# ScalarE's weight split between the last exponentials, and the conv swish split on VectorE

## The chip, the cores and the metric
One of the eight cores of one Trainium2 chip runs the kernel. The metric is the device time in microseconds of one execution. TensorE (PE) multiplies, ScalarE (ACT) applies functions and casts, VectorE (DVE) and GpSimd (POOL) do elementwise work, and SyncE (SP) issues the DMAs. All of them work at the same time and meet at semaphores.

## The reference, cut to what matters
A hybrid encoder layer on 256 tokens of width 1024, all in float32:
```
proj = x @ w_in                                   # 48 blocks of 128 columns
conv_u, q, k, v, gates = split(proj)
h = a * sigmoid(gate)                             # a, gate: halves of conv_u
h = depthwise_conv_31(h) + b_dw
conv_out = silu(layer_norm(h) * g + b) @ w_conv   # swish: the change touches it
p = softmax(q k^T / sqrt(128) - slope * dist, with a sink per head)   # 8 heads
attn_out = (p @ v) @ w_attn
mixed = (g_conv * conv_out + g_attn * attn_out) @ w_out
x1 = layer_norm(alpha * x + mixed)
out = layer_norm(alpha * x1 + moe(x1))            # 32 experts, two per token
```

## The kernel before, in words
The mixing part is a loop over 72 weight blocks b, written out on every engine: 48 of w_in (numbers 0 to 47), 8 of the attention projection (48 to 55, B_ATTN), 8 of the conv projection (56 to 63, B_CONV) and 8 of w_out (64 to 71, B_OUT). Products are made in the type fp32r, which keeps fewer bits than float32, so each operand is split into a high part (a cast) and a low part (what is left), and TensorE adds three products: high by high, high by low and low by high. For one block and 256 tokens that is 8 tiles k of 3 matmuls, 24 in all (L1250 to L1252).

A weight block goes through four stages. SP loads it into one of four buffers raw (L408). ScalarE casts it in two halves of 512 columns into one of two buffers w_hi (split_hi, L567). GpSimd subtracts to make w_lo (split_lo, L502). TensorE multiplies. ScalarE may write the first half of w_hi for block b once TensorE is through the first half of block b-2 (half_done), the second half once block b-2 is done (block_done). SP may load block b once the low parts of block b-4 are made.

Each engine runs its own list in a fixed order. ScalarE's in iteration b is: split_hi(b); the exponentials of two heads when b is 32 to 35 (L602), and at 35 the exponential of the sinks; in odd iterations evacuate(q) with q = (b-3)/2, which empties the bank of blocks 2q and 2q+1; from 36 on the scaling of the probabilities of head b-36 (normalize, L609), from 39 on the copy of a turned head (copy_pT), from 40 on the high part of an attention result. VectorE's list holds the taps of the depthwise convolution (L813), the scores (L906), the denominators at 36, the mean and variance of the conv norm, and the gating of the projections. The conv norm ends with `scale()`, which multiplies acc by 1/std. Then ScalarE applies the swish with scale and bias, in iterations 53, 54 and 55 for tiles 0 to 2, 3 to 5, 6 and 7 (conv_silu): once into x_hi as fp32r (L629), and once into acc as float32 (L630). VectorE, in iteration 55, makes x_lo = acc - x_hi for the eight tiles (L982). Block 56, the first of the conv projection, takes tile k when c_lo_done has counted k+1. Between blocks 55 and 56 TensorE writes two banks for later use (L1375).

The mean of the conv norm is made by TensorE (average, L1340) after block 44, from a sum that VectorE delivers with `summed` (L843).

Of the kernel before, what the change touches and what calls it, by code (L numbers as in the profile page):

```python
# [9 lines left out]
ALU = mybir.AluOpType  # L10
# [59 lines left out]
B_SILU = 53  # L70

# [84 lines left out]
def encoder_kernel(nc, xT, x, consts, dists, chan, rows, w_in, w_attn, w_conv, w_out, ln1, ln2, w_router,  # L156
                   w_gate_up, w_down, out):
    with ExitStack() as ctx:
# [151 lines left out]
        std_done, scaled, silu_done, c_lo_done = (sem(n) for n in ("std_done", "scaled", "silu_done", "c_lo_done"))  # L310
# [246 lines left out]
        def _(act):  # L557
            def split_hi(b):
                act.wait_ge(raw_loaded[b % RAW], 16 * (b // RAW + 1))
                n = splits_before(b)  # L560
                for h in range(2):
                    m = slice(h * HALF, (h + 1) * HALF)
                    if n >= SPLIT and h == 0:
                        act.wait_ge(half_done, n - SPLIT + 1)
                    elif n >= SPLIT:
                        act.wait_ge(block_done, split_block(n - SPLIT) + 1)
                    nc.scalar.copy(w_hi[:, n % SPLIT, m], raw[:, b % RAW, m]).then_inc(w_hi_done, 1)  # L567
# [54 lines left out]
            def conv_silu(tiles):  # L622

                act.wait_ge(x_lo_done, 2)
                act.wait_ge(block_done, N_IN)
                for i in tiles:
                    act.wait_ge(scaled, i // 2 + 1)
                    g, c = par[:, A_LNG + i:A_LNG + i + 1], par[:, A_LNB + i:A_LNB + i + 1]
                    nc.scalar.activation(x_hi[:, i, :], acc[:, i, :], ACT.Silu, scale=g, bias=c)  # L629
                    nc.scalar.activation(acc[:, i, :], acc[:, i, :], ACT.Silu, scale=g, bias=c).then_inc(silu_done, 1)  # L630
# [4 lines left out]
            for b in range(N_BLOCKS):  # L635
                if b not in NATIVE:
                    split_hi(b)
                if 32 <= b <= 35:
                    for h in (2 * (b - 32), 2 * (b - 32) + 1):
                        exponentials(h)  # L640
                    if b == 35:
# [146 lines left out]
        def _(dve):  # L788
# [149 lines left out]

            for c in range(2):
# [4 lines left out]
            for b in range(N_BLOCKS):  # L944
# [32 lines left out]
                if b == B_VAR + 3:  # L977
                    scale()
                if b == B_SILU + 2:
                    for i in range(KT):  # L980
                        dve.wait_ge(silu_done, i + 1)
                        nc.vector.tensor_tensor(x_lo[:, i, :], acc[:, i, :], x_hi[:, i, :].bitcast(F32),  # L982
                                                ALU.subtract).then_inc(c_lo_done, 1)
# [669 lines left out]
```

## Time and profile before
| | |
|---|---|
| median of 3 runs | 487.08 us (486.75 to 487.19) |
| the profiled execution | 486.77 us, its span (first to last instruction) 484.6 us |
| granted TensorE clock, mean | 0.992 |
| mixing part, up to the end of block 71 | about 236 us |
| the rest: norm, router, experts, last norm | about 248 us |

Times in the rows are microseconds from the start of the span. In a timeline row the first number is the start, the second the length, xN says that N instructions were merged, and a bracket names the idle time of the engine before it and what ended it. Matmuls are pipelined: one lasts 0.28 us, the next begins 0.12 us after it.

### The profile page before, as it was taken

Reading aid. Unit: us, or ns where it says so; the run is one execution under the profiler, and the core shown is the slowest. Engines: PE = TensorE matmul, PEld = TensorE weight load, DVE = VectorE, ACT = ScalarE, POOL = GpSimd, SP = SyncE. Lnnn points to the kernel's source line nnn. Section 1 sums busy time; section 2 is a strip of 40 time slices with the busy share of each in tenths; the row PEclk is TensorE's granted clock in tenths of the full one; section 3 lists DMA queues with packets and bytes.
Section 4 is the critical chain, followed back from the end, with each engine's and each line's share of the span. In section 5 each row is a group of like instructions: output and inputs, shape, how many; then the busy total and the mean of one; then the engine's idle time right before and its main releaser. Section 6 shows DMA issues by size and latency. Waiting matters only on the chain.

```text
span 484.6 us, 7686 instructions
## 1 busy us (share of the span) xinstructions
PE 467.1 (96%) x2816; PEld 329.7 (68%) x2816; DVE 245.6 (51%) x536; ACT 202.4 (42%) x447; POOL 223.2 (46%) x187
## 2 busy tenths in 40 slices
PE   8999999999999999999998999999999999999991
PEld 6999999888999999998884464443334444444431
DVE  2079999759997546560469442222222222222116
ACT  3544455488775687454425241212122222222212
POOL 2898989855866778999235321110001111111002
PEclk9999999999999999999999999999999999999996
DMA  8799989532533354557974999999999999999922
GB/s 291 257 355 378 354 284 360 193 131 88 194 131 121 121 168 156 199 174 277 428 292 164 395 419 381 427 422 421 420 422 421 422 420 422 421 421 421 421 97 88
DMA packets 26370, 145.13 MB, mean 299 GB/s; under 512 B 3040, under 2 KB 3296, under 8 KB 13792
## 3 DMA queue, kind: packets, MB, share of 16 engines
q1 hardware_dynamic: 26336, 144.67, 75.9%
q8 instruction: 23, 0.38, 0.3%
q14 instruction: 11, 0.09, 0.1%
HBM read 143.61 MB, written 1.05 MB: 298 GB/s over the span
## 4 chain that ended last, share of the span: by engine, by line
PE 86%; DVE 6%; ACT 3%; DMA 2%; issue 1%; SPq 1%; POOL 1%; DVEq 0%; ACTq 0%
PE bank L1498 21%; PE bank L1250 13%; PE bank L1252 13%; PE bank L1251 13%; PE bank L1533 12%; PE bank L1548 3%; PE bank L1549 3%; DMA raw<-in_w_in 2%; PE bank L1328 1%; PE bank L1306 1%; PE bank L1522 1%; DVE info L1137 1%; POOL w_lo L502 1%; PE bank L1472 1%; PE bank L1473 1%
## 5 line engine op out<-in xcount | busy, mean ns | idle before, releaser
L502 POOL TENSOR_TENSOR w_lo<-raw,w_hi 128x512 fp32r<-128x512 f32 x140 | 183.1, 1326 | 46.8 <-ACT w_hi L567 43.3
L567 ACT CAST w_hi<-raw 128x512 fp32r<-128x512 f32 x140 | 85.2, 620 | 80.1 <-PE bank L1252 75.6
L1250 PE MATMUL bank<-x_hi,w_hi 128*128 128x256 f32 x400 | 115.4, 289 | 1.3 <-POOL w_lo L502 1.3
L1252 PE MATMUL bank<-x_hi,w_lo 128*128 128x256 f32 x400 | 113.1, 283 | 0.0
L1251 PE MATMUL bank<-x_lo,w_hi 128*128 128x256 f32 x400 | 113.1, 283 | 0.0
L813 DVE SCALAR_TENSOR_TENSOR bank<-slots,par,bank 128x256 f32<-128x256 f32 x232 | 92.3, 481 | 0.2
L528 POOL COPY raw<-gates 128x512 f32 x28 | 19.8, 706 | 153.1 <-PE bank L1498 134.6
L1498 PE MATMUL bank<-slots,raw 128*64 128x512 f32 x320 | 84.5, 592 | 0.0
L1250 PEld LDWEIGHTS bank<-x_hi,w_hi 128*128 128x128 f32 x400 | 76.6, 192 | 2.0 <-issue 1.3
L1251 PEld LDWEIGHTS bank<-x_lo,w_hi 128*128 128x128 f32 x400 | 76.7, 192 | 0.3
L1252 PEld LDWEIGHTS bank<-x_hi,w_lo 128*128 128x128 f32 x400 | 76.7, 192 | 0.0
L1533 PE MATMUL bank<-slots,kT 128*64 128x512 f32 x256 | 58.5, 598 | 0.4 <-ACT kT L723 0.4
L1498 PEld LDWEIGHTS bank<-slots,raw 128*64 128x64 f32 x320 | 27.5, 137 | 44.8 <-issue 44.4
L1162 DVE SCALAR_TENSOR_TENSOR pT<-pT,kT,bank 128x256 f32<-128x256 f32 x16 | 7.7, 481 | 89.6 <-ACT pT L717 89.6
L1176 DVE TENSOR_TENSOR w_lo<-bank,w_hi 128x512 fp32r<-128x512 f32 x32 | 22.1, 691 | 57.2 <-ACT w_hi L730 57.2
L717 ACT ACTIVATE pT<-bank 128x256 f32<-128x256 f32 x16 | 6.1, 384 | 94.2 <-PE bank L1498 94.2
L1533 PEld LDWEIGHTS bank<-slots,kT 128*64 128x64 f32 x256 | 17.2, 136 | 28.3 <-issue 28.1
L730 ACT CAST w_hi<-bank 128x512 fp32r<-128x512 f32 x32 | 18.8, 586 | 36.8 <-PE bank L1533 36.8
L1548 PE MATMUL bank<-w_hi,w_lo 128*128 128x512 f32 x64 | 28.2, 440 | 1.2 <-DVE gates L1183 0.9
L1498 PE MATMUL bank<-spare,raw 128*64 128x512 f32 x64 | 28.1, 592 | 0.0
L1498 PE MATMUL bank<-extra,raw 128*64 128x512 f32 x64 | 28.1, 592 | 0.0
L1498 PE MATMUL bank<-late,raw 128*64 128x512 f32 x64 | 28.1, 592 | 0.0
(213 smaller groups left out, 657.1 us busy)
## 6 DMA issues: line engine op xcount, KB each, us to landing
slots<-in_w_gate_up SPq DMA_DIRECT2D x40, 1024.0 KB, 13.2
slots<-in_w_down SPq DMA_DIRECT2D x32, 1024.0 KB, 13.8
raw<-in_w_in SPq DMA_DIRECT2D x48, 512.0 KB, 4.3
extra<-in_w_gate_up SPq DMA_DIRECT2D x8, 1024.0 KB, 13.2
spare<-in_w_gate_up SPq DMA_DIRECT2D x8, 1024.0 KB, 16.1
late<-in_w_gate_up SPq DMA_DIRECT2D x8, 1024.0 KB, 16.3
raw<-in_w_attn SPq DMA_DIRECT2D x8, 512.0 KB, 3.2
raw<-in_w_conv SPq DMA_DIRECT2D x8, 512.0 KB, 3.3
```

What stands on the lines that cost most here:

```text
L502: nc.gpsimd.tensor_tensor(w_lo[:, n % SPLIT, m], raw[:, b % RAW, m], w_hi[:, n % SPLIT, m].bitcast(F32), ALU.subtract).then_inc(w_lo_done, 1)
L528: ins = nc.gpsimd.tensor_copy(xg[u][:, :, j * WIN:(j + 1) * WIN], xgT[:, :, bass.ds(at, WIN)])
L567: nc.scalar.copy(w_hi[:, n % SPLIT, m], raw[:, b % RAW, m]).then_inc(w_hi_done, 1)
L730: nc.scalar.copy(y_hi[:, c * HALF:(c + 1) * HALF], y_bank[c][:]).then_inc(y_hi_done, 1)
L813: ins = nc.vector.scalar_tensor_tensor(dst, h_pad[:, i, tap:tap + SEQ], w, so_far, ALU.mult, ALU.add)
L1176: nc.vector.tensor_tensor(y_lo[:, n], y_bank[c][:], y_hi[:, n].bitcast(F32), ALU.subtract).then_inc(y_lo_done, 1)
L1250: mm(dst, ah, bh, start=first, stop=False, **kw)
L1251: mm(dst, ah, bl, start=False, stop=False, **kw)
L1252: return mm(dst, al, bh, start=False, stop=last, **kw)
L1498: ins = mm(gu_bank[j * WIN:(j + 1) * WIN, :], xg[u][:, k, j * WIN:(j + 1) * WIN], weights(j, k // (KT // 2), k % (KT // 2) == 0)[:, n], st ...
L1533: ins = mm(y_bank[c][j * WIN:(j + 1) * WIN, :], hT[:, k, j * WIN:(j + 1) * WIN], w[:, k, c * HALF:(c + 1) * HALF], start=(k == 0), stop=(k ...
L1548: mm(dst, s, y_hi[:, n], start=False, stop=False, skip_group_check=True)
```

## The change
Two things are edited.

First, ScalarE no longer casts block 36 (LAST_EXP + 1) in iteration 36. It casts its first half between the exponentials of head 6 and head 7 in iteration 35, and its second half behind head 7, ahead of the exponential of the sinks. `split_hi` gets an argument for the halves.

Second, ScalarE applies the swish once per tile, into acc. VectorE makes the high part: in iteration 54 for tiles 0 to 3 and in iteration 55 for tiles 4 to 7 it copies acc to x_hi (a cast to fp32r), waits for that copy by a new semaphore c_hi_done, and subtracts to make x_lo. The wait that x_hi may be overwritten (block_done at N_IN) moves from ScalarE to VectorE.

```diff
+LAST_EXP = 35
...
-            def split_hi(b):
+            def split_hi(b, halves=(0, 1)):
                 act.wait_ge(raw_loaded[b % RAW], 16 * (b // RAW + 1))
                 n = splits_before(b)
-                for h in range(2):
+                for h in halves:
...
             def conv_silu(tiles):
 
-                act.wait_ge(x_lo_done, 2)
-                act.wait_ge(block_done, N_IN)
                 for i in tiles:
                     act.wait_ge(scaled, i // 2 + 1)
                     g, c = par[:, A_LNG + i:A_LNG + i + 1], par[:, A_LNB + i:A_LNB + i + 1]
-                    nc.scalar.activation(x_hi[:, i, :], acc[:, i, :], ACT.Silu, scale=g, bias=c)
                     nc.scalar.activation(acc[:, i, :], acc[:, i, :], ACT.Silu, scale=g, bias=c).then_inc(silu_done, 1)
...
-                if b not in NATIVE:
+                if b not in NATIVE and b != LAST_EXP + 1:
                     split_hi(b)
-                if 32 <= b <= 35:
-                    for h in (2 * (b - 32), 2 * (b - 32) + 1):
-                        exponentials(h)
-                    if b == 35:
+                if 32 <= b <= LAST_EXP:
+                    h = 2 * (b - 32)
+                    exponentials(h)
+                    if b == LAST_EXP:
+                        split_hi(b + 1, (0,))
+                    exponentials(h + 1)
+                    if b == LAST_EXP:
+                        split_hi(b + 1, (1,))
                         act.wait_ge(sink_in, 1)
...
+            def split_conv(tiles):
+
+                for i in tiles:
+                    dve.wait_ge(silu_done, i + 1)
+                    nc.vector.tensor_copy(x_hi[:, i, :], acc[:, i, :]).then_inc(c_hi_done, 1)
+                    dve.wait_ge(c_hi_done, i + 1)
+                    nc.vector.tensor_tensor(x_lo[:, i, :], acc[:, i, :], x_hi[:, i, :].bitcast(F32),
+                                            ALU.subtract).then_inc(c_lo_done, 1)
...
+                if b == B_SILU + 1:
+                    dve.wait_ge(block_done, N_IN)
+                    split_conv(range(0, 4))
                 if b == B_SILU + 2:
-                    for i in range(KT):
-                        dve.wait_ge(silu_done, i + 1)
-                        nc.vector.tensor_tensor(x_lo[:, i, :], acc[:, i, :], x_hi[:, i, :].bitcast(F32),
-                                                ALU.subtract).then_inc(c_lo_done, 1)
+                    split_conv(range(4, KT))
```

## Rows read from the trace of the kernel before

**Rows 1.** The page's first part: busy us (share of the span) xinstructions.
```profile
PE 467.1 (96%) x2816; PEld 329.7 (68%) x2816; DVE 245.6 (51%) x536; ACT 202.4 (42%) x447; POOL 223.2 (46%) x187
```

**Rows 2.** Who waited for whom, PE: us in total, times, longest.
```profile
PE bank L1250 <- POOL w_lo L502: 2.3, 4, 1.1
```

**Rows 3.** Timeline of PE around the start of block 36.
```profile
118.18 0.28 PE L1252 MATMUL bank<-x_hi,w_lo 128*128 128x256 f32 x1
119.60 0.35 PE L1250 MATMUL bank<-x_hi,w_hi 128*128 128x256 f32 x1 [1.14 <-POOL w_lo L502]
119.80 0.28 PE L1251 MATMUL bank<-x_lo,w_hi 128*128 128x256 f32 x1
```

**Rows 4.** Timeline of PE: end of block 54, starts of blocks 55 and 56.
```profile
186.77 0.28 PE L1252 MATMUL bank<-a_hi,w_lo 128*128 128x256 f32 x1
187.77 0.39 PE L1250 MATMUL bank<-a_hi,w_hi 128*128 128x256 f32 x1 [0.72 <-POOL w_lo L502]
...
191.22 0.28 PE L1250 MATMUL bank<-x_hi,w_hi 128*128 128x256 f32 x1
```

**Rows 5.** Windows: us, busy of PE, PEld, DVE, ACT, POOL, PEclk, DMA, GB/s.
```profile
190.00:214.00 24.00, 24.00 (x201) 23.91 (x200) 12.41 (x15) 11.41 (x20) 23.55 (x18) 1.00 0.58 188
```

**Rows 6.** Timeline of ACT: first exponential of head 6, casts of blocks 36, 37.
```profile
113.27 0.51 ACT L602 ACTIVATE slots<-slots,small 128x256 f32<-128x256 f32 x1
...
117.49 1.14 ACT L567 CAST w_hi<-raw 128x512 fp32r<-128x512 f32 x2
...
119.33 1.13 ACT L567 CAST w_hi<-raw 128x512 fp32r<-128x512 f32 x2
```

**Rows 7.** Timeline of POOL: low parts from block 36 on.
```profile
118.19 10.06 POOL L502 TENSOR_TENSOR w_lo<-raw,w_hi 128x512 fp32r<-128x512 f32 x8 [3.45 <-ACT w_hi L567]
```

**Rows 8.** Timeline of DVE: taps of iterations 34 and 35, last sum.
```profile
112.14 5.58 DVE L813 SCALAR_TENSOR_TENSOR bank<-slots,par,bank 128x256 f32<-128x256 f32 x14
...
152.22 0.69 DVE L843 TENSOR_TENSOR sig<-bank,slots 128x512 f32<-128x512 f32 x1
```

**Rows 9.** Timeline of PE: the mean of the conv norm.
```profile
155.08 1.03 PE L1340 MATMUL bank<-sig,mean_ones 128*128 128x256 f32 x4
```

**Rows 10.** Timeline of ACT: the two swishes of tile 0.
```profile
178.52 0.60 ACT L629 ACTIVATE x_hi<-slots,par 128x256 fp32r<-128x256 f32 x1
179.02 0.59 ACT L630 ACTIVATE slots<-slots,par 128x256 f32<-128x256 f32 x1
```

**Rows 11.** Timeline of POOL: one half of block 53, first half of 55.
```profile
180.50 1.31 POOL L502 TENSOR_TENSOR w_lo<-raw,w_hi 128x512 fp32r<-128x512 f32 x1
...
186.17 1.55 POOL L502 TENSOR_TENSOR w_lo<-raw,w_hi 128x512 fp32r<-128x512 f32 x1 [1.44 <-ACT w_hi L567]
```

**Rows 12.** Timeline of DVE: five of the eight conv subtractions.
```profile
185.16 1.09 DVE L982 TENSOR_TENSOR x_lo<-slots,x_hi 128x256 fp32r<-128x256 f32 x3
...
186.50 1.50 DVE L982 TENSOR_TENSOR x_lo<-slots,x_hi 128x256 fp32r<-128x256 f32 x1
187.92 1.51 DVE L982 TENSOR_TENSOR x_lo<-slots,x_hi 128x256 fp32r<-128x256 f32 x1
```

**Rows 13.** Timeline of DVE in the router and expert stages.
```profile
260.13 2.40 DVE L1137 CAST info<-weights 128x4 fp32r<-128x4 f32 x2
...
265.51 2.02 DVE L1169 TENSOR_SCALAR w_lo<-con,kT 128x256 fp32r<-128x256 f32 x1
267.45 2.57 DVE L1132 TENSOR_TENSOR gat<-con,rt 128x256 fp32r<-128x256 f32 x1
...
286.12 0.34 DVE L1169 TENSOR_SCALAR w_lo<-con,kT 128x256 fp32r<-128x256 f32 x1
...
299.95 0.41 DVE L1132 TENSOR_TENSOR gat<-con,rt 128x256 fp32r<-128x256 f32 x1
```

**Rows 14.** Timeline of POOL in the same stage.
```profile
259.95 5.12 POOL L517 TENSOR_TENSOR xt<-xt,gates 128x1024 f32<-128x1024 f32 x2 [12.99 <-DVE starts L1123]
265.04 4.70 POOL L520 TENSOR_TENSOR xt<-xt,gates 128x1024 f32<-128x1024 f32 x2
```

More of the change, by code:

```diff
@@ L309, in encoder_kernel @@
         summed, squares_summed = sem("summed"), sem("squares_summed")
-        std_done, scaled, silu_done, c_lo_done = (sem(n) for n in ("std_done", "scaled", "silu_done", "c_lo_done"))
+        std_done, scaled, silu_done = (sem(n) for n in ("std_done", "scaled", "silu_done"))
+        c_hi_done, c_lo_done = sem("c_hi_done"), sem("c_lo_done")
         dve_step = sem("dve_step")
```

## The prediction
> **What bounds the kernel now.** I read the page's first part, then the list of who waited for whom, then the timelines of TensorE (PE), ScalarE (ACT), GpSimd (POOL) and VectorE (DVE) around the two edits, and last the windows behind them. PE is busy 96% of the span [rows 1], so what an edit is worth is the PE idle time that it removes or makes. PE's waits on POOL for a weight block are four, 2.3 us together [rows 2], and two of them lie where the edits are. The first is before block 36. The last matmul of block 35 begins at 118.18, matmuls begin 0.12 apart, so block 36 could begin at 118.30; it begins at 119.60, and its second matmul 0.20 later [rows 3]. Cost 1.30 + 0.08 of restart = 1.38 us. The second is before block 55: 186.77 + 0.12 = 186.89 was possible, 187.77 came [rows 4], cost 0.88 + 0.08 = 0.96. A block is 24 matmuls, 2.87 us. Behind them PE is busy for all 24 us of the window from 190 to 214 [rows 5], and everything later is paced by PE or fed by semaphores that move with it; a PE shift is handed on whole. What is to be seen: the total on offer is small (about 2.3 us), so a new wait of the same size decides the sign.
>
> **Part 1, the exponentials.** In iteration 35 ACT runs the exponentials of heads 6 and 7 from 113.27 and comes to the two casts of block 36 at 117.49, to those of block 37 at 119.33, without a pause between [rows 6]. POOL had been idle 3.45 us before 118.19, since 114.74 [rows 7]. After: cast 36 first half at 114.26 (two exponentials of 0.49 behind 113.27), its input condition (half of block 34 done) holds at 114.2; exponentials of head 7; second half at 115.77 (block 34 done at 115.6). POOL begins at about 114.95 and has both low halves by 117.8. Block 36 begins at 118.30, saving 1.38. But no ACT work is removed: the two casts (2 x 0.52) only change places with head 7, the sink exponential, the table load and the gate sigmoids, so ACT reaches block 37 at 119.33 as before. Its first low half is ready at 119.33 + 0.62 + 0.08 + 1.28 + 0.13 = 121.44, and PE wants it at 118.30 + 2.87 = 121.17: a new wait of 0.27 + 0.08. What is late next is thus this block. Sum of part 1: 1.38 - 0.35 = **1.03 us gained**. Bounds: 0.6 if block 37 comes 0.4 later, 1.38 if it does not wait.
>
> What is delayed costs nothing: the sink exponential ends near 116.5 and VectorE asks for it only after its 14 taps, at 117.7 [rows 8]; the gate sigmoids end near 118.7, and block 38 (125 us) is the first to need their bank. The next place where a fixed amount of work could eat the gain is the mean: VectorE's last sum is at 152.22 [rows 8], done at 152.9, and PE takes it at 155.08 [rows 9]; after a shift of 1.03 a slack of 1.1 is left. No DMA is moved past another; SP waits on w_lo_done, which comes earlier.
>
> **Part 2, what is removed.** Each of eight tiles loses one of two swishes, 0.60 long and 0.49 apart [rows 10], 3.9 us of ACT. The two ACT waits before them had long been satisfied; they move to VectorE and are satisfied there too (block 47 ended near 165). ACT then casts block 54 at 180.0 and 181.4, and block 55 at 183.4 instead of 185.49; POOL, which had idled 1.4 us before 186.17 [rows 11], delivers the first half of 55 in time. That removes the 0.96.
>
> **Part 2, what is added.** On VectorE eight copies 128x256 f32 to fp32r, SBUF to SBUF, each followed by a wait for that copy and then the subtraction. The trace has no such copy. Nearest rows: a TENSOR_SCALAR of the same shape and types took 0.34 at 286.12 [rows 13]. A subtraction alone takes 0.42, three run in 1.09 [rows 12]. So a free tile costs 0.34 + 0.04 + 0.34 to 0.42, about 0.75 us, and eight are 6 us: hidden, since VectorE idles there. That is the lower bound of the cost, zero for PE.
>
> The upper bound is contention with POOL. The last subtractions of before took 1.50 and 1.51, begin 1.42 apart [rows 12], and did so just when POOL was running without a break, its own instruction stretched to 1.55 from 1.25 (eight in 10.06, rows 7) [rows 7, 11]: one VectorE instruction gets in per POOL instruction and makes POOL 0.2 later. The copy is of the kind that is held as well: small casts of SBUF to fp32r that began at 260.13 took 2.40 for the two, the TENSOR_SCALAR at 265.51 took 2.02, the two-input one behind it at 267.45 took 2.57 [rows 13], against POOL instructions of 2.4 to 2.6 in the same place [rows 14]. The last pair also shows that POOL takes its turn between two queued VectorE instructions. So I price copy and subtraction at one POOL instruction each while POOL has work, about 1.38 and 1.45, not 0.75 for both.
>
> On this the Trainium skill speaks against the change: SBUF — State Buffer, "Who interferes with whom", says that a VectorE copy or cast between SBUF tensors can run in a mode that takes the port pair shared with GpSimd, as an exclusive lock for the whole instruction. The rows agree (2.40 us for two casts of four elements). By that rule the sum is the slower one below; if a copy with its single input were free of it, the sum would be the faster one.
>
> POOL will have no breaks: it is late from 176.7 on and, with ACT ahead, always finds a cast ready. Interleaving, in the clock of before: VectorE issues copy 0 at 179.5, during the POOL instruction that ends about 180.5 (the next is at 180.50 [rows 11]). From there each turn is one POOL instruction: copy 0 at 180.5, subtraction 0 at 181.9, copy 1 183.35, sub 1 184.75, copy 2 186.2, sub 2 187.6, copy 3 189.05, sub 3 190.45, then the gating of a bank (0.7, not held), copy 4 191.9, sub 4 193.3, copy 5 194.75. POOL has then done block 57 and the first half of 58 and runs dry, because 58's second half needs PE to finish block 56. The rest is free: sub 5 done at 195.5, tile 6 196.25, tile 7 196.97. PE reaches block 56 at 191.22 [rows 4] less 0.96 = 190.26. Tiles 0 to 3 are in time (tile 3 at 190.7, wanted at 191.3); tile 4 is wanted at 191.7 and is there at 193.6, tile 7 at 197.0. Block 56 ends at 197.0 + 0.1 + 0.4 = 197.5. Before it ended at 191.22 + 2.87 = 194.1. So part 2, its gain of 0.96 included, **costs 3.4 us**. Behind the waiting copies stand the two attention gatings; PE needs their banks only in blocks 58 and 60, after 200, so they cost nothing. PE's following blocks find their weights ready. The refill queue on SP that waits for the last swish stands behind work that comes far later, at 223.
>
> **Sum.** +3.4 - 1.03 = +2.4 us. The profiled execution is 484.6 of span, 486.77 in time; the median of the runs is 487.08, 0.3 more. Span 487.0, time 489.2, and for the median 487.08 + 2.4 = **489.5 us**.
>
> **Rivals.**
> *Faster: the copy is not held.* Then only subtractions take turns, copy i+1 runs inside a POOL instruction, the eighth tile is done near 190.9, before its use at 192.8, and PE does not wait. Gain 1.03 + 0.96 = 2.0, 485.1 us. For it: taps with one SBUF tensor input go at 0.40 apart (14 in 5.58) while POOL works [rows 8]. Against: the casts and the TENSOR_SCALAR of [rows 13]. It decides once tile 7 is done by about 194. Chance 0.17.
> *Near nothing: copy and subtraction pass in one gap.* For it: at 299.95 a two-input instruction followed a held one directly and took 0.41 [rows 13]. Against: there POOL's next instruction came with a gap, at 267.45 without one it went first, and here a semaphore wait stands between. A tile then costs about 1.65, tile 7 at 194, PE stalls some 1.2, net -0.8: 486.3. Chance 0.09.
> *Part 1 does nothing* because block 37 takes the wait wholly. It would need ACT 1 us later at 119.33; it only adds 1 us to each case (490.5 in the likeliest). Chance 0.03.
> *Slower still: TensorE's clock.* PE would be idle about 4 of 7 us in block 56. The granted clock is 1.00 in the window shown [rows 5], where PE has no gap; no row shows it with such gaps here. If it fell to the lower level for two blocks, 2.9 us each more at most: up to 495. Chance 0.04.
> *The forecast*, 0.67. Its own range: turns of 1.30 to 1.55 us instead of 1.42, ten of them, are -1.2 to +1.3, and one more held copy is 1.2: 488.2 to 491.2.
>
> **Numbers.** A difference under 0.2% (1 us) can hardly be told from none by this measurement. Faster than 486.1: 0.17 and a third of the second rival, 0.20. Within: the rest of it and the low tail of the forecast, 0.08. Slower than 488.05: 0.72. The range must reach the faster case to leave out no more than 2 in 10: 484.9 to 491.2.
>
> **What would show it.** Part 1: no PE idle time at block 36, some 0.2 to 0.4 us at block 37; the cast of 36 right behind head 6. Part 2: no wait at block 55; the copies on VectorE 1.3 to 1.5 us each for tiles 1 to 4 and near 0.34 for the last; PE idle 3.5 to 4.5 us in block 56, released by VectorE's subtraction; POOL's instructions 1.4 to 1.5. I am wrong if the copies take 0.3 to 0.4 throughout, or if POOL pauses between blocks 53 and 57 so that several tiles slip through.

## The result and the profile after

The changed kernel takes 492.31 us (median of 5 runs, 489.7 to 494.67) against 486.84 us beside it (5 runs, 486.75 to 487.19). The ratio is 1.0089, with a 95% interval of 1.0068 to 1.0109: slower, by 4.3 us by the ratio and by 5.5 by the medians, where +2.4 was forecast. By the ratio (1.0089 x 486.84 = 491.2) the time lies at the upper edge of the range; the median itself is above it. The profiled execution is the slowest of the five, 494.67 us with a span of 492.8, so it shows a loss of 8.2 us of span, more than the typical run has.

The page of the changed kernel, its first part and the granted clock in 40 slices; both stand against [rows 1] and the clock in [rows 5]:

```profile
PE 474.2 (96%) x2816; PEld 333.4 (68%) x2816; DVE 256.4 (52%) x544; ACT 198.8 (40%) x439; POOL 223.5 (45%) x187
...
PEclk9999999999999999999999799999999999999996
```

PE runs the same 2816 matmuls and is busy 7.1 us longer [rows 1]. Waits don't count as busy, so matmuls themselves have become slower somewhere, and the 7 in the clock row (slice 23, about 271 to 283 us) says where to look besides the place of the edit.

Who waited for whom, PE of the changed kernel (us in total, times, longest):

```profile
PE bank L1262 <- DVE x_lo L948: 2.5, 2, 1.4
PE bank L1534 <- DVE pT L1174: 1.7, 1, 1.7
...
PE bank L1262 <- POOL w_lo L504: 0.2, 1, 0.2
```

Of the 2.3 us of waits for POOL in [rows 2], 0.2 is left. VectorE's subtraction is the new releaser at the top.

**Part 1.** Timeline of ScalarE after (start, us, engine, line, operation), against [rows 6]:

```profile
114.97 0.51 ACT L604 ACTIVATE slots<-slots,small 128x256 f32<-128x256 f32 x1
...
115.97 0.60 ACT L569 CAST w_hi<-raw 128x512 fp32r<-128x512 f32 x1
...
117.47 0.60 ACT L569 CAST w_hi<-raw 128x512 fp32r<-128x512 f32 x1
...
121.03 1.13 ACT L569 CAST w_hi<-raw 128x512 fp32r<-128x512 f32 x2
```

and of TensorE, against [rows 3]:

```profile
119.88 0.28 PE L1264 MATMUL bank<-x_hi,w_lo 128*128 128x256 f32 x1
120.00 0.28 PE L1262 MATMUL bank<-x_hi,w_hi 128*128 128x256 f32 x1
...
122.76 0.28 PE L1264 MATMUL bank<-x_hi,w_lo 128*128 128x256 f32 x1
123.09 0.39 PE L1262 MATMUL bank<-x_hi,w_hi 128*128 128x256 f32 x1
123.31 0.28 PE L1263 MATMUL bank<-x_lo,w_hi 128*128 128x256 f32 x1
```

The two casts stand between and behind the exponentials. Block 36 follows block 35 at 0.12, with no wait. ScalarE comes to block 37 at 121.03, 6.06 us behind its first exponential, exactly as in [rows 6] (119.33 - 113.27), so block 37 is late: 123.09 instead of 122.88, and its second matmul 0.22 later instead of 0.12. Cost 0.21 + 0.10 = 0.31; forecast 0.35.

**Part 2.** Timeline of VectorE after, against [rows 12]:

```profile
180.10 1.23 DVE L946 CAST x_hi<-slots 128x256 fp32r<-128x256 f32 x1
181.37 1.40 DVE L948 TENSOR_TENSOR x_lo<-slots,x_hi 128x256 fp32r<-128x256 f32 x1
182.69 1.38 DVE L946 CAST x_hi<-slots 128x256 fp32r<-128x256 f32 x1
184.11 1.41 DVE L948 TENSOR_TENSOR x_lo<-slots,x_hi 128x256 fp32r<-128x256 f32 x1
...
191.53 0.78 DVE L946 CAST x_hi<-slots 128x256 fp32r<-128x256 f32 x1
192.35 1.37 DVE L948 TENSOR_TENSOR x_lo<-slots,x_hi 128x256 fp32r<-128x256 f32 x1
193.64 1.36 DVE L946 CAST x_hi<-slots 128x256 fp32r<-128x256 f32 x1
195.04 0.42 DVE L948 TENSOR_TENSOR x_lo<-slots,x_hi 128x256 fp32r<-128x256 f32 x1
195.38 0.28 DVE L946 CAST x_hi<-slots 128x256 fp32r<-128x256 f32 x1
```

of GpSimd, whose thirteen halves run without a break, 1.34 us each:

```profile
177.38 17.48 POOL L504 TENSOR_TENSOR w_lo<-raw,w_hi 128x512 fp32r<-128x512 f32 x13 [2.51 <-ACT w_hi L569]
198.59 1.29 POOL L504 TENSOR_TENSOR w_lo<-raw,w_hi 128x512 fp32r<-128x512 f32 x1 [3.73 <-ACT w_hi L569]
```

and of TensorE in block 56 (in brackets: idle before, releaser), against [rows 4]:

```profile
190.88 0.28 PE L1262 MATMUL bank<-x_hi,w_hi 128*128 128x256 f32 x1
...
193.87 0.36 PE L1262 MATMUL bank<-x_hi,w_hi 128*128 128x256 f32 x1 [1.41 <-DVE x_lo L948]
...
195.52 0.58 PE L1262 MATMUL bank<-x_hi,w_hi 128*128 128x256 f32 x1 [1.06 <-DVE x_lo L948]
```

One VectorE instruction gets in for each of POOL's. Copy and subtraction take a turn each until POOL runs dry at 194.86; from then on a copy takes 0.28 and a subtraction 0.42. Tiles 4 and 5 come too late. Block 55 no longer waits: its matmuls go at 0.12.

Windows of the changed kernel (us, busy of PE, PEld, DVE, ACT, POOL with counts, granted clock, DMA share, GB/s):

```profile
194.00:196.00 2.00, 0.94 (x5) 0.73 (x6) 1.93 (x4) 0.00 (x0) 0.85 (x1) 0.80 0.73 248
196.00:198.00 2.00, 2.00 (x11) 2.00 (x11) 1.36 (x4) 0.11 (x1) 0.00 (x0) 0.50 0.04 14
198.00:200.00 2.00, 2.00 (x17) 2.00 (x16) 0.00 (x0) 0.75 (x2) 1.29 (x1) 0.85 0.00 0
...
268.00:271.00 3.00, 1.28 (x8) 1.04 (x6) 3.00 (x4) 1.07 (x7) 3.00 (x2) 0.88 0.98 410
271.00:274.00 3.00, 2.67 (x7) 0.93 (x9) 3.00 (x2) 1.05 (x6) 3.00 (x2) 0.50 1.03 429
274.00:277.00 3.00, 3.00 (x10) 1.05 (x8) 1.66 (x4) 0.58 (x1) 0.87 (x2) 0.50 0.87 358
```

Behind the two waits the clock is granted at 0.50, which is the lower level, 1.2 GHz of 2.4, and PE gets through 11 matmuls in 2 us instead of 17. The same comes at 271 to 277, 75 us behind the edit, after a PE gap of 1.72 us before `turn_h`.

**Where the time went.** The stretches between the same matmuls of PE, in us, from the timelines of the profiled executions (labels as in the experiments):

| stretch | before | after | e1 | e2 | e3 | e4 | e9 | e10 | e11 |
|---|---|---|---|---|---|---|---|---|---|
| start to first three-product matmul | 13.4 | 15.6 | 15.4 | 15.6 | 13.4 | 15.2 | 15.3 | 15.3 | 13.4 |
| first scores to first `turn_p` (part 1) | 31.0 | 29.9 | 29.9 | 31.0 | 29.9 | 29.9 | 29.9 | 31.0 | 29.9 |
| first `turn_p` to the writes before block 56 (wait at 55) | 65.3 | 64.3 | 65.3 | 64.3 | 64.3 | 64.3 | 64.3 | 65.3 | 64.3 |
| these writes to block 64 | 23.5 | 28.1 | 23.5 | 27.4 | 23.8 | 25.3 | 27.4 | 23.5 | 23.8 |
| of that, block 56 | 2.86 | 6.77 | 2.86 | 6.42 | 2.86 | 4.36 | 6.44 | 2.86 | 2.86 |
| of that, block 63 | 2.88 | 3.19 | 2.88 | 3.19 | 3.19 | 3.19 | 3.19 | 2.88 | 3.19 |
| blocks 64 to 66 | 8.25 | 8.59 | 8.25 | 8.54 | 8.58 | 8.54 | 8.55 | 8.24 | 8.55 |
| first `turn_h` to the sorted gather | 11.5 | 14.4 | 12.9 | 11.5 | 12.8 | 11.5 | 11.4 | 11.4 | 11.5 |
| last matmul to the end of the span | 9.8 | 10.3 | 9.8 | 10.3 | 10.3 | 9.8 | 10.3 | 9.8 | 10.3 |
| span | 484.6 | 492.8 | 486.5 | 490.3 | 485.3 | 486.1 | 488.7 | 486.1 | 484.4 |

In the profiled execution: part 1 -1.1, wait at block 55 -1.0, the writes to block 64 +4.6, blocks 64 to 66 +0.3, the stretch behind `turn_h` +2.9, the end +0.5, the start +2.1. These sum to +8.3, against 8.2 of span; the rest is in small differences of other stretches. The stretch behind `turn_h`, the end and the start lie far from both edits, so the experiments had to say which of them belong to the change. Block 63, blocks 64 to 66 and the end are longer by 0.3, 0.3 and 0.5 in the columns with part 2 (e4, which has half of it, keeps the end of before), and not in the three without it (before, e1, e10).

### The profile page after: what moved, and what is told of

It is laid out like the page before. It is cut to its first block, busy times and chain, and to the rows that moved or that the text cites. A ratio compares the mean times of both kernels' runs of the same rounds, so it can differ in the third digit from the quotient of the medians.

```text
span 492.8 us, 7685 instructions
## 1 busy us (share of the span) xinstructions
PE 474.2 (96%) x2816; PEld 333.4 (68%) x2816; DVE 256.4 (52%) x544; ACT 198.8 (40%) x439; POOL 223.5 (45%) x187
## 3 DMA queue, kind: packets, MB, share of 16 engines
HBM read 143.61 MB, written 1.05 MB: 294 GB/s over the span
## 4 chain that ended last, share of the span: by engine, by line
PE 86%; DVE 9%; ACT 2%; issue 1%; DMA 1%; POOL 0%; SPq 0%; DVEq 0%
PE bank L1510 21%; PE bank L1545 12%; PE bank L1262 12%; PE bank L1264 12%; PE bank L1263 12%; PE bank L1560 3%; PE bank L1561 3%; PE bank L1284 2%; DVE x_hi L946 1%; PE bank L1340 1%; PE bank L1318 1%; DVE x_lo L948 1%; DMA raw<-in_w_in 1%; PE bank L1534 1%; DVE info L1149 1%
## 5 line engine op out<-in xcount | busy, mean ns | idle before, releaser
L1262 PE MATMUL bank<-x_hi,w_hi 128*128 128x256 f32 x400 | 116.6, 292 | 2.5 <-DVE x_lo L948 2.5
L1545 PE MATMUL bank<-slots,kT 128*64 128x512 f32 x256 | 61.2, 623 | 0.3 <-ACT kT L726 0.3
L1510 PE MATMUL bank<-spare,raw 128*64 128x512 f32 x64 | 28.1, 593 | 0.0
L1510 PE MATMUL bank<-late,raw 128*64 128x512 f32 x64 | 28.1, 592 | 0.0
L1510 PE MATMUL bank<-extra,raw 128*64 128x512 f32 x64 | 28.1, 592 | 0.0
## 6 DMA issues: line engine op xcount, KB each, us to landing
slots<-in_w_down SPq DMA_DIRECT2D x32, 1024.0 KB, 14.4
```

The source lines that it names most:

```text
L1262: mm(dst, ah, bh, start=first, stop=False, **kw)
L1510: ins = mm(gu_bank[j * WIN:(j + 1) * WIN, :], xg[u][:, k, j * WIN:(j + 1) * WIN], weights(j, k // (KT // 2), k % (KT // 2) == 0)[:, n], st ...
L1545: ins = mm(y_bank[c][j * WIN:(j + 1) * WIN, :], hT[:, k, j * WIN:(j + 1) * WIN], w[:, k, c * HALF:(c + 1) * HALF], start=(k == 0), stop=(k ...
```

## Experiments

Beside the later runs the kernel before took 488.2 to 488.4 in the median (single runs from 486.7 to 489.9, and one of 2682.67 that is left out of the ratios) instead of 486.84, so a ratio is to be read before a time, and the stretches of the profiles before both.

**e1: part 1 alone.** The changed kernel with the swish as before.

```diff
 conv_silu (ScalarE)
+                act.wait_ge(x_lo_done, 2)
+                act.wait_ge(block_done, N_IN)
...
+                    nc.scalar.activation(x_hi[:, i, :], acc[:, i, :], ACT.Silu, scale=g, bias=c)
                     nc.scalar.activation(acc[:, i, :], acc[:, i, :], ACT.Silu, scale=g, bias=c).then_inc(silu_done, 1)
...
 VectorE, iteration 55
-                    split_conv(range(4, KT))
+                    for i in range(KT):
+                        dve.wait_ge(silu_done, i + 1)
+                        nc.vector.tensor_tensor(x_lo[:, i, :], acc[:, i, :], x_hi[:, i, :].bitcast(F32),
+                                                ALU.subtract).then_inc(c_lo_done, 1)
 and in iteration 54
-                if b == B_SILU + 1:
-                    dve.wait_ge(block_done, N_IN)
-                    split_conv(range(0, 4))
```

> Part 1 alone: ScalarE casts block 36 between the last exponentials, the conv swish is split as in the kernel before. Theory (the whole loss lies in part 2): the 1.38 us before block 36 go, a new wait of 0.3 to 0.4 us appears before block 37, sum -1.0 us, about 485.8 us, and the granted clock stays at its upper level through the mixing part. Rival (part 1 costs too, by moving table load and gate sigmoids 1 us later): no gain or a loss, 486.8 us or more. Rival on the clock: any shift in time can bring the fall of the clock at the start of the expert stage, then single executions stand 3 us above the others.

Measured 488.6 us (12 runs, 485.69 to 488.88), ratio 0.9999 [0.9981, 1.0017]. No difference can be told in the time: three runs lie at 485.7 to 486.2, nine at 488.5 to 488.9. The stretch of part 1 is 1.1 shorter (29.9 for 31.0), block 37 waits as in the changed kernel, and the wait before block 55 is still there:

```profile
188.19 0.39 PE L1265 MATMUL bank<-a_hi,w_hi 128*128 128x256 f32 x1 [0.71 <-POOL w_lo L504]
```

What hid the gain in this profile is the start (+2.0) and the stretch behind `turn_h` (+1.4), where no line differs from before.

**e2: part 2 alone.** The exponentials and the casts of block 36 in the old order.

```diff
-                if b not in NATIVE and b != LAST_EXP + 1:
+                if b not in NATIVE:
                     split_hi(b)
...
-                    if b == LAST_EXP:
-                        split_hi(b + 1, (0,))
...
-                        split_hi(b + 1, (1,))
```

> Part 2 alone: exponentials as before, VectorE makes the high part of the swish. Theory (copies and subtractions each wait for a GpSimd instruction): copies of tiles 0 to 5 last 1.2 to 1.4 us, TensorE idles 3.5 to 4 us in block 56, block 56 ends 3.5 to 4.5 us later than before, and TensorE's clock falls behind these gaps; 490 to 491 us where the clock falls once, about 3 us more in executions where it falls again at the start of the expert stage. Rival (the two parts only hurt together): about 487 us.

Measured 492.39 us (6 runs, 490.38 to 493.06), ratio 1.0076 [1.0052, 1.0099]. The loss is part 2's. Its timeline and window of TensorE:

```profile
194.93 0.36 PE L1258 MATMUL bank<-x_hi,w_hi 128*128 128x256 f32 x1 [1.42 <-DVE x_lo L944]
196.57 0.39 PE L1258 MATMUL bank<-x_hi,w_hi 128*128 128x256 f32 x1 [1.05 <-DVE x_lo L944]
```
```profile
190.00:200.00 10.00, 7.46 (x54) 6.56 (x53) 8.27 (x12) 2.48 (x4) 6.66 (x6) 1.00 0.45 157
```

Here the clock stayed at 1.00, and block 56 lasts 6.42 instead of 2.86: the stall costs 3.6. With the 0.3 of block 63 the writes come to block 64 in 27.4, 3.9 more than before. The changed kernel's 28.1 is this and 0.8 of clock.

**e3: both parts, the swish written to PSUM.** If the copies are held by GpSimd, they must be free once their operands are not all in SBUF. ScalarE writes the swish to banks 3, 4 and 7 (two tiles each, then bank 3 again), and VectorE waits for a pair of tiles.

```diff
+        def silu_at(i):
+            return (bank[3], bank[4], bank[7], bank[3])[i // 2][:, (i % 2) * SEQ:(i % 2 + 1) * SEQ]
...
-                    act.wait_ge(scaled, i // 2 + 1)
+                    act.wait_ge(scaled, KT // 2 if i in (4, 5) else i // 2 + 1)
+                    if i >= 6:
+                        act.wait_ge(c_lo_done, 2)
...
-                    nc.scalar.activation(acc[:, i, :], acc[:, i, :], ACT.Silu, scale=g, bias=c).then_inc(silu_done, 1)
+                    nc.scalar.activation(silu_at(i), acc[:, i, :], ACT.Silu, scale=g, bias=c).then_inc(silu_done, 1)
...
-                    dve.wait_ge(silu_done, i + 1)
-                    nc.vector.tensor_copy(x_hi[:, i, :], acc[:, i, :]).then_inc(c_hi_done, 1)
+                    dve.wait_ge(silu_done, i // 2 * 2 + 2)
+                    nc.vector.tensor_copy(x_hi[:, i, :], silu_at(i)).then_inc(c_hi_done, 1)
                     dve.wait_ge(c_hi_done, i + 1)
-                    nc.vector.tensor_tensor(x_lo[:, i, :], acc[:, i, :], x_hi[:, i, :].bitcast(F32),
+                    nc.vector.tensor_tensor(x_lo[:, i, :], silu_at(i), x_hi[:, i, :].bitcast(F32),
```

> Both parts, but ScalarE writes the swish into three PSUM banks (3, 4 and 7, two tiles each, the first used twice), and VectorE copies and subtracts from there, so that neither of its instructions has two SBUF inputs or is a copy from SBUF to SBUF. Same number of VectorE instructions, same waits. Theory of the shared access: each copy and each subtraction lasts about 0.42 us although GpSimd works, all eight tiles are done near 188.5 us, no wait in block 56 nor at block 55, no fall of the clock near 195; -2.0 us, 484.8 us. Rival (eight more instructions with a wait between are what costs, or ScalarE running ahead): still 489 us or more.

Measured 487.28 us (12 runs, 485.65 to 488.72), ratio 0.9986 [0.9969, 1.0003]. Timelines of VectorE and of GpSimd:

```profile
178.68 0.42 DVE L952 CAST x_hi<-bank 128x256 fp32r<-128x256 f32 x1
179.13 0.43 DVE L954 TENSOR_TENSOR x_lo<-bank,x_hi 128x256 fp32r<-128x256 f32 x1
...
186.64 0.43 DVE L954 TENSOR_TENSOR x_lo<-bank,x_hi 128x256 fp32r<-128x256 f32 x1
```
```profile
175.74 15.23 POOL L508 TENSOR_TENSOR w_lo<-raw,w_hi 128x512 fp32r<-128x512 f32 x12 [2.51 <-ACT w_hi L573]
```

GpSimd works without a break, 1.27 each, and neither copy nor subtraction is held. Tile 7 is there at 187.1, PE does not wait in block 56 or 55, and the writes come 1.9 us earlier than before (188.8 for 190.7). Block 56 lasts 2.86, as before. In block 63 0.3 is lost: there PE's weight load waits for GpSimd, and GpSimd has stood idle ahead of it, where in the kernel before it works from 190.56 to 211.88 without a break.

```profile
199.03 5.52 POOL L508 TENSOR_TENSOR w_lo<-raw,w_hi 128x512 fp32r<-128x512 f32 x4 [1.85 <-ACT w_hi L573]
```
```profile
211.03 0.19 PEld L1268 LDWEIGHTS bank<-x_hi,w_hi 128*128 128x128 f32 x1 [0.21 <-POOL w_lo L508]
```

ScalarE's cast that GpSimd waits for stands behind a cast into `a_hi`, and that one waits for a gating multiplication of VectorE, which takes 1.81 us here and 0.98 before. No run changes this multiplication alone, so this chain is read from the timelines and not shown. Behind `turn_h` 1.3 is given back (12.8 for 11.5); the clock in 262 to 271 is 0.81. The time is level with the kernel before beside it, and the expected 484.8 us was missed.

**e4: half of it.** VectorE copies tiles 0 to 3 only, ScalarE applies the swish twice for tiles 4 to 7.

```diff
+                    if i >= 4:
+                        act.wait_ge(x_lo_done, 2)
+                        act.wait_ge(block_done, N_IN)
+                        nc.scalar.activation(x_hi[:, i, :], acc[:, i, :], ACT.Silu, scale=g, bias=c)
...
-                    nc.vector.tensor_copy(x_hi[:, i, :], acc[:, i, :]).then_inc(c_hi_done, 1)
-                    dve.wait_ge(c_hi_done, i + 1)
+                    if i < 4:
+                        nc.vector.tensor_copy(x_hi[:, i, :], acc[:, i, :]).then_inc(c_hi_done, 1)
+                        dve.wait_ge(c_hi_done, i + 1)
```

> Both parts, but VectorE makes the high part of tiles 0 to 3 only; ScalarE makes it for tiles 4 to 7 by a second swish, as in the kernel before. Four copies are left. Theory (one GpSimd instruction of 1.4 us per held VectorE instruction): the subtractions of tiles 4 to 7 come one turn apart, the eighth tile near 195.5 us, 1.5 us earlier than with eight copies; TensorE idles about 2 us in block 56, net +0.5 to +1.5 us, 487.5 to 488.5 us. Rival (the loss comes from the first tiles or from the clock alone): as with eight copies, 490 us or more.

Measured 488.24 us (12 runs, 486.56 to 489.41), ratio 0.9994 [0.9979, 1.0009]. The stall shrinks with the number of held instructions: block 56 is 1.5 us longer than before, with all eight copies 3.6. Of the expected net loss of 0.5 to 1.5 us nothing shows in the ratio. Where POOL pauses, single ones slip through. VectorE:

```profile
185.08 0.28 DVE L951 CAST x_hi<-slots 128x256 fp32r<-128x256 f32 x1
185.40 1.47 DVE L953 TENSOR_TENSOR x_lo<-slots,x_hi 128x256 fp32r<-128x256 f32 x1
186.79 1.38 DVE L951 CAST x_hi<-slots 128x256 fp32r<-128x256 f32 x1
188.20 0.43 DVE L953 TENSOR_TENSOR x_lo<-slots,x_hi 128x256 fp32r<-128x256 f32 x1
```

**e5: the changed kernel, PE kept busy in block 56.** Unread matmuls before tiles 4 and 5; is the rest of the loss the clock?

```diff
                     if tile_ready is not None:
+                        if b == B_CONV and k in (4, 5):
+                            for _ in range(8 if k == 4 else 6):
+                                mm(bank[7][:, 0:SEQ], ones[:], iota[:, 0:SEQ], start=True, stop=True)
                         pe.wait_ge(tile_ready, k + 1)
```

> The changed kernel with 8 and 6 unread matmuls of 256 columns put before the waits for tiles 4 and 5 in block 56, where TensorE only waits. Nothing else is changed. Theory (about 3.8 us of waiting for the tiles, and on top of it a fall of the clock that costs 0.8 us where it comes): granted clock 1.00 from 190 to 200, block 56 ends about as late as in the part-2-alone run (3.8 us of wait, no fall), 0 to 1 us faster than the changed kernel. Rival (the fall of the clock is the main loss): 3 us faster or more, near 488 us.

Measured 493.23 us (4 runs, 492.97 to 494.68), ratio 1.0116 [1.0082, 1.0149]. A miss by its size: fourteen such matmuls are 28 records of 0.22, 3.6 and 2.7 us, longer than the waits that they should fill. Block 56 lasts 8.9 us instead of the changed kernel's 6.8. The clock stayed at 1.00 from 190 to 200, but what it costs can't be read from a run that adds more than it saves.

```profile
190.80 3.62 PE L1281 MATMUL bank<-con,ones 128*128 128x256 f32 x16
...
194.61 2.75 PE L1281 MATMUL bank<-con,ones 128*128 128x256 f32 x12
```

**e8: the changed kernel again**, unedited, beside e5 to e7.

> The changed kernel once more, beside the others on one chip. Copies of 1.2 to 1.4 us for tiles 0 to 5 again, stall in block 56 of 3.8 to 4.7 us; 490 to 494 us, where the spread comes from TensorE's clock at three places: the first 4 us of matmuls, block 56, and the start of the expert stage.

Measured 491.64 us (7 runs, 490.36 to 493.88), ratio 1.0072 [1.0051, 1.0094]. The waits repeat to a hundredth (1.41 and 1.05). The clock does not: in the windows 196 to 198 and 198 to 200 it is 0.68 and 0.50 (0.50 and 0.85 in the first profile), in 271 to 277 0.63 and 0.80 (0.50 and 0.50), and the stretch behind `turn_h` is 13.0 instead of 14.4. This profile also has a wait that no other profile has, far ahead of part 1:

```profile
88.01 0.39 PE L1262 MATMUL bank<-x_hi,w_hi 128*128 128x256 f32 x1 [1.94 <-POOL w_lo L504]
```

A weight load came late; ScalarE had waited 5.03 us for it until 86.00. So the clock is the larger part of the scatter between these profiles, but not all of it.

**e6: before, with POOL's work in the expert stage held back.** The casts of [rows 13] stand in front of PE's gap at `turn_h` and are held by POOL [rows 14]; are they what PE waits for?

```diff
             pool.wait_ge(load_known, 1)
+            pool.wait_ge(gat_built, 3)
             pool.wait_ge(x1_turned, 2 * TT)
```

> The kernel before with one wait added on GpSimd: its four long multiplications and additions of xt begin only when VectorE has built the gather matrix of the third pair (gat_built at 3), so not while VectorE casts into info and builds the matrices. Theory (the same blocking as in the conv stage): the casts that took 2.4 us take 0.25, TensorE's gap of 1.7 us before the first turn of h shrinks to below 0.6, no fall of the clock at the start of the expert stage; 1 to 1.5 us faster than before. Rival (the casts are slow by themselves, or GpSimd's later end delays the sorted copies by as much): no gain.

Measured 488.5 us (12 runs, 486.75 to 489.83), ratio 1.0009 [0.9991, 1.0026]. The expected gain did not come. VectorE:

```profile
260.13 0.22 DVE L1138 CAST info<-weights 128x4 fp32r<-128x4 f32 x2
...
265.11 0.48 DVE L1163 SCALAR_TENSOR_TENSOR pT<-pT,kT,bank 128x256 f32<-128x256 f32 x1 [4.27 <-ACT pT L718]
```

The two casts fall from 2.40 to 0.22, but the instruction that PE waits for now waits 4.27 us for ScalarE's swish, and starts when it did. PE's gap is still 1.72. The held casts lay beside the path.

**e7: e3 with e6's line.**

```diff
             pool.wait_ge(load_known, 1)
+            pool.wait_ge(gat_built, 3)
```

> Both parts with the swish in PSUM, and GpSimd's work on xt held back as in the run named late pool. Theory: -1.0 (block 36), -1.0 (block 55), -1.2 (first turn of h), no falls of the clock but at the very start: 483.5 to 484.5 us, or 1.5 us more in executions whose first matmuls run at the lower clock. Rival: the shifts only move a fall of the clock elsewhere, 486 us or more.

Measured 487.25 us (12 runs, 485.52 to 488.8), ratio 0.998 [0.9962, 0.9998]; the 484 was missed. The gap is as long as before, and here too the clock falls behind it. Window of TensorE (the granted clock is 0.81):

```profile
262.00:271.00 9.00, 6.85 (x28) 2.62 (x26) 1.23 (x5) 2.60 (x13) 4.29 (x2) 0.81 0.98 401
```

So this line doesn't shorten the gap; what can be tried is to fill it.

**e9 and e10: both kernels with PE's gaps filled.** Three unread matmuls before the first `turn_h` in both; in the changed kernel also three and two before tiles 4 and 5 of block 56.

```diff
 both
             def turn_h(p):
+                if is_pair(p, 0):
+                    keep_warm(bank[2][:, 0:SEQ], 3, iota[:, 0:SEQ])
                 pe.wait_ge(h_ready, p + 1)
 e9 only
                     if tile_ready is not None:
+                        if b == B_CONV and k in (4, 5):
+                            for _ in range(3 if k == 4 else 2):
+                                mm(bank[7][:, 0:SEQ], ones[:], iota[:, 0:SEQ], start=True, stop=True)
```

> The changed kernel with unread float32 matmuls of 256 columns (0.43 us each) where TensorE only waits: 3 and 2 before tiles 4 and 5 of block 56, 3 before the first turn of h in the expert stage. Theory (the loss beyond the forecast is the granted clock that falls in these two gaps): granted clock 1.00 from 190 to 200 and from 262 to 280, the stage from the writes before block 56 to block 64 takes 27.3 us as in the part-2-alone run, and the kernel takes 488.5 to 489.5 us, 1.5 to 2 us more only where the first matmuls run at the lower level. Rival (the fall does not come from the gaps, or costs nothing): 491 us and more, as without the fill.

> The kernel before with the 3 unread matmuls before the first turn of h. Theory (before only seldom loses the clock there, its slower executions come from the very start): within 0.5 us of before in its faster executions, 486.8 us; the highest ones, above 489 us, are gone. Rival (the fill delays the turn): 0.5 us slower or more.

e9: 489.43 us (10 runs, 489.0 to 490.66), ratio to the kernel before 1.0033 [1.002, 1.0046]. e10: 486.96 us (8 runs, 486.62 to 488.2), ratio 0.9971 [0.9961, 0.9982]. Windows of e9:

```profile
190.00:200.00 10.00, 9.62 (x64) 8.16 (x64) 6.93 (x11) 2.48 (x4) 6.45 (x6) 1.00 0.36 120
262.00:280.00 18.00, 17.25 (x82) 7.24 (x80) 12.91 (x25) 3.97 (x16) 10.34 (x5) 1.00 0.84 329
```

The clock is 1.00 in both places. The stall of block 56 is still paid in full (6.44 against 6.42 in e2): the unread matmuls only lie in it. The stretch behind `turn_h` is 11.4. Both filled, the changed kernel is behind the kernel before by 489.43 - 486.96 = 2.5 us in the medians, 488.7 - 486.1 = 2.6 in the profiled spans, whose starts are alike, and 3.0 by the ratios (1.0033 / 0.9971 = 1.0062). Filling brings the changed kernel from 1.0072 to 1.0033, about 1.9 us, and its lowest and highest run from 3.5 us apart (e8) to 1.7. The kernel before is 1.4 us lower with the filling (0.9971), but whether the filling did that is open: its median beside e10 is 488.39, yet 5 of the 16 single runs lie at 486.7 to 487.1, no higher than seven of e10's eight (486.6 to 487.4). Its slower runs can come from the start (below), which the filling doesn't touch. This is what was expected of e10: no difference from the faster runs of before.

**e11 and e12: e3 with the gap filled**; e12 with five instead of three unread matmuls at the kernel's start besides.

```diff
 both, on top of e3
+                if is_pair(p, 0):
+                    keep_warm(bank[2][:, 0:SEQ], 3, iota[:, 0:SEQ])
 e12 only
-WARM_START, WARM_NORM, WARM_TURN, WARM_ROUTE, WARM_PLACE = 3, 2, 1, 11, 2
+WARM_START, WARM_NORM, WARM_TURN, WARM_ROUTE, WARM_PLACE = 5, 2, 1, 11, 2
```

> Both parts with the swish in PSUM, and the 3 unread matmuls before the first turn of h. Theory (1.3 us of its gain were lost to a fall of the clock in that gap): 484.8 us where the first matmuls run at the upper level, 486.5 us otherwise; the stage between the first expert matmul and the sorted gather takes 20.6 us as in before, not 21.9. Rival (the fall has another cause): 485.7 and 487.3 us as without the fill.

> As the last one, and 5 instead of 3 unread matmuls at the very start, so that TensorE has no gap of 0.7 us before its first weight block. Theory: the executions whose first matmuls take 0.79 us instead of 0.38 become rare, 484.8 us in most executions, 2.0 us faster than before's faster ones. Rival (the level at the start does not depend on that gap): the same two groups as without it, 1.5 to 2 us apart.

e11: 485.56 us (5 runs, 485.37 to 486.27), ratio 0.9943 [0.9929, 0.9957]. e12: 485.65 us (5 runs, 485.43 to 486.5), ratio 0.9946 [0.9932, 0.996]. Both beat both kernels, the one before by 0.55% and the changed one by 1.3 to 1.4% (0.9943 over 1.0072 and over 1.0089). Against e10, which has the same filling, e11 is 1.4 us faster (0.9943 / 0.9971 gives the same): that is what the change's two ideas are worth once VectorE is not held. The 2.0 us forecast for that case is not reached; in the profiled spans blocks 63 to 66 and the end are 1.1 longer, as in every kernel with all of part 2. The 484.8 us expected of e11 were missed; its profiled execution loses another 0.7 in the expert stage near 455 us, where e12's does not (spans 484.4 and 483.9). e12's two more matmuls make no difference that these runs can tell.

## Why the prediction came out as it did

**Part 1: right.** Forecast -1.38 + 0.35 = -1.03. Measured -1.1 in every kernel of the table that has it, and 0 in e2 and e10, which don't. What is late next was named rightly: block 37, by 0.31.

**Part 2, what is removed: right.** The wait before block 55 is gone wherever part 2 is in, and there in e1. Forecast -0.96, measured -1.0; the restart was read 0.02 too short (the second matmul of block 55 comes 0.22 behind the first, not 0.20).

**Part 2, the turns: right, and the sign hung on them.** Turns were forecast at about 1.38 and 1.45; they are 1.38 and 1.40. Tile 4 was forecast for 193.6, 3.3 us behind PE's start of block 56, and PE took it at 193.87, 3.0 behind. The stall was 3.4 + 0.96 = 4.35 in the forecast and is 3.6 in e2 (6.42 - 2.86). The 0.8 between them is at the end of the row: the copy of tile 4 got in after 0.78 instead of a whole turn, and a tile behind the last turn takes 0.66 (195.38 to 196.04) instead of 0.75. Two of the rivals fall with this row. "The copy is not held" was wrong of this kernel, but e3 makes its mechanism true by the place of the operand alone, and its writes before block 56 come 1.9 us earlier, for the 2.0 that the rival priced. "Copy and subtraction in one gap" did not happen here before POOL ran dry; e4 shows a like passage twice, where POOL paused.

The trace agrees here with the Trainium skill, SBUF — State Buffer, "Who interferes with whom", on both counts: a copy from SBUF to SBUF is locked out by GpSimd for a whole instruction (1.38 us against 0.28), and a VectorE instruction with at most one SBUF input, outside the mode with two ports, is not (0.42 and 0.43 in e3, GpSimd busy throughout).

**The sum: the mechanism of the main term was right, and the number came close partly by luck.** With the gaps filled the forecast of +2.4 stands at +2.5 to +3.0 (e9 against e10), but the parts differ from the forecast's. In the two profiled executions part 1 gives -1.1, the wait at block 55 -1.0 and the stall +3.6, which is +1.5, for the forecast's +2.4. Another +1.1 comes from places that the prediction put at nothing ("PE's following blocks find their weights ready", "a PE shift is handed on whole"): block 63 +0.3, blocks 64 to 66 +0.3, the end +0.5. All ten profiles with part 2 have the first two and nine of them the third; of the four without part 2 none has any. (Of the end's 0.5 some 0.2 doesn't reach the device time, which is 1.8 to 2.0 us above the span with part 2 and 2.1 to 2.2 without.) For block 63 the rows under e3 show a wait for GpSimd; what delays blocks 64 to 66 and the end is open. The two errors, 0.8 too much and 1.1 too little, nearly cancel.

As the change was made, it is +4.3 by the first ratio and +3.5 by e8's (0.0072 x 488.2). What the sum lacked here is the clock: it was the rival "Slower still: TensorE's clock", given 0.04 and no place in the sum. Its mechanism came: the clock fell in block 56 in two of the three profiles that left the two waits as they were (after and e8, not e2), and cost 28.12 - 27.35 = 0.8 and 28.65 - 27.35 = 1.3 us, less than the 2.9 for each block that was allowed. The range of the forecast case was also added up wrongly: 489.5 + 1.3 is 490.8, and with one more held copy 492.0, not 491.2, and the measured time lies between these two. What was not foreseen is the second place. PE's gap before `turn_h` is in the profile of before with the same 1.72 us, and the clock stays at 1.00 behind it, so no row pointed to a cost. In the ten profiles that left this gap as it was, the stretch behind it took 12.7 to 14.4 us in six (after, e1, e3, e5, e7, e8) and 11.5 in four (before, e2, e4, e6); in the four that filled it, 11.4 or 11.5. That the loss lies in the clock behind this gap rests on these rows and on e9 to e12. Why the same gap sometimes brings the clock down and sometimes not is open: kernels reach it some microseconds apart, and no run shifted that time alone. Open too is whether the change makes the fall more likely there: unfilled the two kernels are 0.72% and 0.89% apart, filled 0.62%, and the intervals overlap.

**The start.** The stretch to the first three-product matmul is 2 us longer in the first profile of the changed kernel, because the 32 matmuls of the native blocks take 9.21 us, where before they take 7.17. Timeline of TensorE, changed kernel and before:

```profile
6.73 9.21 PE L1284 MATMUL bank<-gates,raw 128*128 128x256 f32 x32 [0.79 <-DMA raw<-in_w_in]
```
```profile
6.61 7.17 PE L1272 MATMUL bank<-gates,raw 128*128 128x256 f32 x32 [0.71 <-DMA raw<-in_w_in]
```

It is not the change's: e10, which has neither part, shows it, and e8, the changed kernel itself, does not (13.4). It is the clock again, though the windows say 1.00 there. The trace's list of granted clocks has no entry for the first microseconds, and a window without an entry is shown as 1.00. The first entry, to 1.00, stands at 5.7 us in the profile of before and at 10.9 in that of the changed kernel, and the changed kernel's matmuls begin 0.43 apart until 10.73 and 0.22 apart from 11.02 on. The fourteen profiles fall into two groups: in seven the first entry comes at 4.2 to 6.1 us and no matmul of these blocks is slow, in seven at 10.2 to 10.9 and seven to nine of their steps are 0.4 us or longer. Why an execution falls into one group or the other is open. It makes profiled spans differ by 1.5 to 2 us for no reason of the edits, and is why the stretches are compared here.

## What to carry to other kernels

Before work is moved to VectorE, look at what GpSimd does in that stretch: each copy or two-input operation between SBUF tensors can cost a whole GpSimd instruction, and eight tiles worth 0.66 us each became a row of 16.7 us (180.10 to 196.78); with an operand in PSUM the same work was not held. Where an edit opens a gap of a microsecond or two on TensorE, price the clock behind it too. A forecast that comes out right in its sum is worth checking by its terms: here a stall priced 0.8 us too high hid 1.1 us lost elsewhere. Unread matmuls in a gap cost nothing if they end before the wait does, and their own length if they don't (e5).

## What was not expected of the hardware

- A copy of 128x256 f32 to fp32r takes 0.28 us from SBUF and 0.41 to 0.42 from PSUM, but 1.23 to 1.39 from SBUF beside GpSimd: the slower source is the faster one under load.
- GpSimd pays little for the alternation: 1.34 us an instruction with VectorE's between (thirteen in 17.48), 1.27 with VectorE reading PSUM (twelve in 15.23).
- An unread f32 matmul of 256 columns is two records, about 0.45 us together (sixteen records in 3.62), where fp32r matmuls of 256 columns go at 0.12.
- The granted clock behind the same gaps was 1.00 in one kernel's profile and 0.50 in another's (1.42 and 1.05 us in e2, 1.41 and 1.06 in the changed kernel), and behind the same 1.72 us gap it fell in six profiles of ten. The same sixteen matmuls into `bank` from `slots` and `kT` behind that gap took 3.65 us where it did not fall (before) and 6.42 in the changed kernel.
- The first matmuls took 2 us more in all in seven profiles of fourteen, at twice the usual distance (0.43 for 0.22 us) until the first entry of a granted clock, although a window over them shows 1.00.
